# A decoder layer on one core: the prompt attention's software pipeline with one step less of lag, and the exponential ahead of the copies on ScalarE

### What does this kernel compute?

```python
s = jnp.einsum('bthgd,bchd->bhgtc', q, kc, preferred_element_type=jnp.float32) * ATTN_SCALE
s = jnp.where(mask, s, -jnp.inf)
m = jnp.max(s, axis=-1, keepdims=True)
...
e = jnp.exp(s - m)
p = e / jnp.maximum(jnp.sum(e, axis=-1, keepdims=True), jnp.finfo(jnp.float32).tiny)
o = jnp.einsum('bhgtc,bchd->bthgd', p, vc.astype(jnp.float32))
...
o_b = g[:, :, 0] * o_cmp + g[:, :, 1] * o_sel + g[:, :, 2] * o_win
```

```python
blk = rows[:, idx] + pe[:, None, :]
...
return jax.nn.gelu(blk @ w1) @ w2
```

### What does the change do?

The weights are turned two steps behind the scores instead of three, and the value product follows three steps behind instead of four, so that 32 units take 35 steps instead of 36; these are spread over the same 24 slots. On ScalarE the exponentials of unit v now stand ahead of the copy of the turned weights and of the output copy of the same step. The wait for the second compressed unit stands at step 3 instead of step 4. VectorE's and GpSimd's code stays as it is.

```diff
-        STEPS = NU + 4
+        STEPS = NU + 3
         SLOTS = 2 * (NK - 2)
...
                 for v in prompt_steps(u, h):
                     if v == 0:
                         pe.wait_ge(s["cmp_done"], 1)
-                    if v == 4:
+                    if v == 3:
                         pe.wait_ge(s["cmp_done"], 2)
                     if v < NU:
                         p_scores(v)
-                    if 3 <= v < NU + 3:
-                        p_turn(v - 3)
-                    if v >= 4:
-                        p_pv(v - 4)
+                    if 2 <= v < NU + 2:
+                        p_turn(v - 2)
+                    if v >= 3:
+                        p_pv(v - 3)
...
             def prompt(u, h):
                 for v in prompt_steps(u, h):
-                    if 3 <= v < NU + 3:
-                        p_out(v - 3)
-                    if v >= 4 and PUNITS[v - 4][2] in ("A", "win"):
-                        p_OT(v - 4)
                     if v < NU:
                         p_exp(v)
+                    if 2 <= v < NU + 2:
+                        p_out(v - 2)
+                    if v >= 3 and PUNITS[v - 3][2] in ("A", "win"):
+                        p_OT(v - 3)
```

### What did one profiled run look like?

How to read it: one execution, slowest core, us unless ns; L and a number is a source line. 1 busy time by engine, 2 the same in 40 slices (tenths; PEclk the granted TensorE clock), 3 DMA queues, 4 the chain that set the end, 5 groups by cost and what they waited for, 6 DMA issues and landing times.

```text
span 1351.4 us, 26192 instructions
## 1 busy us (share of the span) xinstructions
PE 1309.7 (97%) x8743; PEld 1109.4 (82%) x8744; DVE 947.8 (70%) x2189; ACT 592.9 (44%) x1050; POOL 277.3 (21%) x491
## 2 busy tenths in 40 slices
PE   9999999989989999989999999999999999999996
PEld 6879988865554767879997988898889889888985
DVE  4462444355642299989987878888887888888886
ACT  4422887634441211114334545544554444445453
POOL 0003322100000177621111111111221121212101
PEclk9998999999999999999998999999999999999998
DMA  7847776679974266768947999999889999998962
GB/s 247 260 144 233 262 270 228 220 298 384 406 315 164 64 240 215 237 211 218 286 139 260 317 318 315 313 313 322 310 311 318 316 310 314 322 315 308 318 197 90
DMA packets 157471, 359.06 MB, mean 266 GB/s; under 512 B 50514, under 2 KB 92178, under 8 KB 153682
## 3 DMA queue, kind: packets, MB, share of 16 engines
q1 hardware_dynamic: 126258, 241.21, 52.3%
q0 software_dynamic: 24512, 110.84, 23.5%
q10 hardware_dynamic: 6624, 6.03, 1.4%
HBM read 341.82 MB, written 53.35 MB: 292 GB/s over the span
## 4 chain that ended last, share of the span: by engine, by line
PE 49%; DVE 4%; issue 2%; DVEq 1%; ACT 0%; POOLq 0%; POOL 0%; ACTq 0%
PE psum L1704 25%; PE psum L1694 7%; PE psum L1693 7%; PE psum L1692 7%; PE psum L1717 2%; PE psum L1214 2%; DVE gated_i L1848 2%; DVE v_lo L1861 0%; DVEq L1848 0%; DVE OT L1844 0%; ACT v_hi L1772 0%; DVE ln_bn L1154 0%; DVE x L1149 0%; DVE gated_lo L1897 0%; DVE x L1169 0%
## 5 line engine op out<-in xcount | busy, mean ns | idle before, releaser
L1694 PE MATMUL psum<-x_hi,u_lo 128*128 128x256 f32 x760 | 215.1, 283 | 0.0
L1693 PE MATMUL psum<-x_lo,u_hi 128*128 128x256 f32 x760 | 215.0, 283 | 0.0
L1692 PE MATMUL psum<-x_hi,u_hi 128*128 128x256 f32 x760 | 214.7, 282 | 0.0
L1861 DVE TENSOR_TENSOR v_lo<-big,v_hi 128x1024 fp32r<-128x1024 f32 x128 | 156.7, 1224 | 35.9 <-ACT v_hi L1772 35.8
L1772 ACT ACTIVATE v_hi<-big 128x1024 fp32r<-128x1024 f32 x128 | 135.3, 1057 | 82.6 <-PE psum L1704 80.4
L1704 PE MATMUL psum<-v_hi,gated_hi 128*128 128x512 f32 x512 | 160.8, 396 | 3.3 <-DVE gated_lo L1897 3.3
L1704 PE MATMUL psum<-v_lo,gated_hi 128*128 128x512 f32 x512 | 159.3, 392 | 0.0
L1704 PE MATMUL psum<-v_hi,gated_lo 128*128 128x512 f32 x512 | 158.9, 392 | 0.0
L1692 PEld LDWEIGHTS psum<-x_hi,u_hi 128*128 128x128 f32 x760 | 145.5, 191 | 3.7
L1693 PEld LDWEIGHTS psum<-x_lo,u_hi 128*128 128x128 f32 x760 | 145.5, 191 | 3.7
L1694 PEld LDWEIGHTS psum<-x_hi,u_lo 128*128 128x128 f32 x760 | 145.5, 191 | 0.0
(11 more groups left out here) (303 smaller groups left out, 2299.2 us busy)
## 6 DMA issues: line engine op xcount, KB each, us to landing
big<-in_peer_v SPq DMA_DIRECT2D x128, 512.0 KB, 4.9
big<-in_peer_u SPq DMA_DIRECT2D x116, 512.0 KB, 5.0
big<-in_a_k SPq DMA_DIRECT2D x8, 2048.0 KB, 12.2
w_then_a_vals<-in_a_v SPq DMA_DIRECT2D x8, 2048.0 KB
keep_ak<-in_a_k POOLq DMA_DIRECT2D x32, 508.0 KB, 5.7
keep_av<-in_a_v POOLq DMA_DIRECT2D x24, 512.0 KB, 5.8
sel_pages<-in_sel_pool SPq DMA_DIRECT2D x64, 128.0 KB, 6.3
wq_ring<-in_peer_wq SPq DMA_DIRECT2D x16, 512.0 KB, 4.4
```

The lines of the kernel that those rows point to most:

```text
L1692: pe.matmul(H[:, 0:SEQ], uh[:, q, kc], x1h[:, k, :], start=(k == 0), stop=False)
L1693: pe.matmul(H[:, 0:SEQ], uh[:, q, kc], x1l[:, k, :], start=False, stop=False)
L1694: mm = pe.matmul(H[:, 0:SEQ], ul[:, q, kc], x1h[:, k, :], start=False, stop=(k == KD - 1))
L1861: ve.tensor_tensor(vl[:, q], vs[:, q], vh[:, q].bitcast(F32), ALU.subtract).then_inc(s["v_lo"], 1)
```

### What were the times without the change?

| | |
|---|---|
| median of 3 runs | 1351.95 us |
| the profiled execution: time, span | 1353.31 us, 1351.4 us |
| PE (TensorE) busy | 1309.7 us, 97% |
| DVE (VectorE) busy | 947.8 us, 70% |
| ACT (ScalarE) busy | 592.9 us, 44% |
| POOL (GpSimd) busy | 277.3 us, 21% |
| granted TensorE clock, mean | 0.991 |
| compression matmuls (L498), 1024 | 129.7 us busy, 0.8 us idle before |

### What happened to the run time?

Change in run time: +1.0%.

The changed kernel takes 1364.81 us, the median of 4 runs (1363.80 to 1368.99), against 1351.91 us before: a ratio of 1.0100, with a 95% interval of 1.0085 to 1.0116. It is slower by 12.9 us; 1361.0 us was predicted. The profiled execution took 1363.77 us, with a span of 1361.7 us.

The account below looks back on a forecast made before the run. The prediction took TensorE as setting the pace. Five large double slots (about 5.7 us) and five 128-key ones (1.0 each) gave about 10.5 us, less 1 us made good: 1361.0 us, between 1356.0 and 1365.0.

Parts of the forecast that it names:

- TensorE sets the pace, and the change saves no work: From 130 to 272 us TensorE is busy 141.75 of 142 us; one step less saves no matmul, copy or byte.
- Slots with one step are safe: Slots with a single step read only what the slot before made, a compression half in between; no loss.
- The shorter lag makes the value product wait for the copy: In double slots the second value product needs ScalarE's first-step copy, behind exponentials: 5.0 us chain against 3.73, about 1.3 more.
- The turn's wait for its weights ends within the copy's chain: In double slots the turn of v-1 waits for same-slot weights, but ends within the copy's chain; nothing added.
- The slot that began with a compressed unit: One of the five large double slots, said to lose little.
- The growth of the slots with two steps: Eleven of 24 slots are double; the last loses nothing, the other ten lose about 10.5 us together.
- the large slots: Five large double slots, about 5.7 us in sum; a 256-key one grows by about 1.3 us.
- the 128-key ones: Five 128-key double slots, with both chain and work shorter, lose an estimated 1.0 us each.
- The addition: Summing the losses of the double slots to about 10.5 us, less 1 us, for a forecast of 1361.0 us.
- About 1 us is made good behind the stage: Behind the slots TensorE stays nearly full, so little is made good; 1 us was taken off.

### Why the direction was right and the size too small

**Main cause.** The pipeline steps stand in slots, one behind each compression half. In nine of the eleven slots in which two steps follow each other directly, TensorE now waits, about 1.2 us on average (11.1 us in all). With the shorter lag the second step's turn (transpose) needs weights that VectorE normalises only behind the mask and maximum of the first step's new scores. With the new order on ScalarE the second step's value product needs a copy that stands behind the first step's exponentials. A slot with 256 keys and the same work as one before took 5.07 us instead of 3.73 us. TensorE was the busiest engine there (141.75 of 142 us busy before, 133.10 after), so the waits lengthen the kernel. Pulling the two steps of such slots apart, with half a compression half between them and the lag and ScalarE's order as changed, brought the kernel back to 1351.55 us, a ratio of 1.0000 (0.9989 to 1.0011). TensorE's granted clock was lower behind one of the waits as well, which by estimate makes up about 2 of the 12.9 us (1.6 in the profiled execution).

**TensorE sets the pace, and the change saves no work: right.** The busy times of TensorE, VectorE and ScalarE differ by less than 3 us between the two kernels. A version with the shorter lag, ScalarE's old order and the normalising first on VectorE, and so with neither of the waits, took 1350.71 us, a ratio of 0.9996 (0.9987 to 1.0006). One step less is worth nothing measurable.

**Slots with one step are safe: right.** TensorE's new waits for VectorE and ScalarE stand only in slots with two.

**The shorter lag makes the value product wait for the copy: the wait is right, its cause is not.** The prediction says that the value product "now" needs the copy made in the slot's first step. It needed that before as well: the value product is one step behind the turn in both kernels. What is new is that ScalarE makes the copy behind the exponentials. With only ScalarE's order changed, and the old lag, the kernel took 1363.31 us, 11.9 us more, and the new waits were all at the value product, for ScalarE. Taking that order back out of the changed kernel gave back 5.5 us (1364.81 to 1359.31 us); taking the shorter lag back out gave 1.5 us (to 1363.31 us), which the spread of four executions does not tell from nothing.

**The turn's wait for its weights ends within the copy's chain, so that it does not count: right for most slots, wrong where a compressed unit stood behind a full one of 256 keys.** With the lag shortened and ScalarE's order left alone, the kernel took 1359.31 us, 7.9 us more, and the new waits were all at the turn, for VectorE. Either edit is a cause; together they cost 12.9 us because the waits overlap. In most slots the value product's wait ends last, as forecast. Where the second step was a compressed unit behind a full one of 256 keys, the turn's wait decided: the scores are short, TensorE came early and waited 1.15 us, and the slot took 4.83 us with both edits and 4.80 with the lag alone. The slot that began with a compressed unit and has a 256-key unit behind it had no such wait (221.51 to 225.21 us), as forecast.

**The growth of the slots with two steps, forecast as 10.5 us: nearly right in sum, and partly by luck.** From the first prompt scores (128.9 us before, 128.2 after) to the last small matmuls of the stage (286.9 and 298.9), the stage grew by 12.7 us. One compression half in it ran partly at a lower granted clock and took 5.28 us instead of 3.65; the other 11.1 us are the slots. The prediction has 5.7 us for the large slots, those with 256-key units, and 5.0 for the 128-key ones. The version with the shorter lag and neither wait has the same pairs of steps, so it shows what each slot takes without waits. Against it the five large slots grew by 1.34, 0, 1.35, 0.91 and 1.14 us, 4.7 in sum, and the five 128-key ones by 0.95 to 1.7 us, 6.4 in sum. The one was put 1 us too high and the other 1.4 us too low.

**The addition: wrong.** 5.7 and 5.0 are 10.7 us and not 10.5, and less the 1 us taken off they give 9.7 us and 1361.6 us. The forecast of 1361.0 us stands 0.6 us below its own terms.

**About 1 us is made good behind the stage: wrong, one of the two steps that failed.** The delay of 12.0 us at the end of the stage stood unchanged at the next three landmarks: the sample attention's last output turns (403.7 and 415.6 us), the output projection (405.1 and 417.1), and the first expert matmuls (706.9 and 718.8). In the two stretches between, TensorE is busy for 108 of 119 us and 292 of 300 us, the same in both kernels. First and last start of the expert matmuls, before and after:

```profile
L1692 PE MATMUL psum<-x_hi,u_hi x760: 277/283/364, 706.9 to 1332.4; 128*128 128x256 f32 x190
...
L1692 PE MATMUL psum<-x_hi,u_hi x760: 277/283/364, 718.8 to 1342.8; 128*128 128x256 f32 x190
```

In the profiled execution 1.5 us came back between these two starts, and there the granted clock differs: 0.78 and 0.54 in the two 5 us stretches from 710 us before, against 0.99 and 0.67 in the two from 720 us after. By these figures the kernel before lost an estimated 1.7 us more to the lower clock there than the changed one, enough for the 1.5 us, so it is no sign of slack.

**TensorE's clock was left out of the sum: the other step that failed, and the larger one.** In the slot that ends at 239.85 us TensorE waited 1.15 us; behind it its granted clock fell: 1.00 up to 240 us, 0.66 on average from 240 to 245. TensorE is back at the upper level (2.4 GHz) from 245 us on. A mean of 0.66 means, by estimate, about two thirds of those 5 us at the lower level (1.2 GHz), and the compression half in it took 1.6 us longer:

```profile
239.26 0.66 PE L557 MATMUL psum<-p_turned,h_keep 128*64 128x128 f32 x8
239.85 5.28 PEld L498 LDWEIGHTS psum<-cmp_pages,w_then_a_vals 128*128 128x128 f32 x32 [0.17 <-issue]
```

The Trainium skill ("TensorE: Matmul & The Clock Gate", Part 1) describes the throttled level as the default, which activity releases. This trace agrees in so far as the lower level came behind a stretch with an idle TensorE. Over 22 executions of the changed kernel the mean granted clock ran from 0.987 to 0.992, with times from 1369.0 down to 1362.6 us. The kernel before had 0.992 or 0.993 in 16 of its 19 executions, but it too fell to 0.988 once (1356.32 us). At an equal clock the two kernels are about 11 us apart: 1362.6 us for the changed one at 0.992, and a median of 1351.6 us for the one before at 0.992. That is an estimate, since only one execution of the changed kernel reached 0.992.

**The account in numbers.** The forecast was 9.05 us above the 1351.95 us it started from, and 12.9 us were measured. Of the 3.85 us between them, about 1.8 are the clock (1.6 us in the profiled execution, some 2 us over all), 1.0 is what was taken off and did not come back, 0.6 is the addition, and 0.4 is the slots. So of the 12.9 us about 11 are the waits themselves, and about 2 are clock. That the waits bring the lower clock is shown as far as this: of the six traces, the three with such waits have throttled stretches between 130 and 272 us, and the three without have none.

### What carries over to other kernels?

In a software pipeline over engines with queues in order, the distance that counted here was not the number of steps but the time between two steps of the engine that sets the pace; check the place where steps stand closest together, here the slots with two. Shortening the lag, or moving new work ahead of old work on a helper engine, was free where everything that the pace-setting engine needs next stood ahead of everything that hangs on what it has just produced. When a change makes two edits, ask of each wait which edit brings it. Where the waits fall on TensorE, allow in the sum for a lower clock behind them.

### What did the runs show of the hardware?

Some waits of 1.2 to 2 us on an otherwise full TensorE were followed by a throttled stretch. With ScalarE's order changed alone, a wait of 1.94 us (to 196.83 us) was followed by the next compression half at 5.28 us instead of 3.65. With the lag shortened alone, a wait of 1.15 us came in the 235 to 240 us stretch, and the granted clock was 0.87 in it and 0.79 in the next 5 us. The version with the two steps apart and the one with the normalising first on VectorE, which have no such waits, stayed at 1.00 from 130 to 272 us. Not every such wait was followed by one: the changed kernel had nine slots with waits and one throttled stretch in the stage, and its longest single wait (1.23 us, to 140.25 us) had a granted clock of 1.00 in the 10 us around and behind it. What decides it is left open.

ScalarE's function-table loads (1.28 us each, two in nearly every slot) did not lengthen the new waits. In the changed kernel the load starts as soon as ScalarE is free, ahead of the wait for the maximum, and is over before the maximum is there: in the slot from 251.29 us it ran from 251.40 to 252.68 us, and the exponential started at 253.91 us, behind the maximum. In the kernel before, where the copies stand ahead, the load can be the later one: in the slot from 201.94 us the maximum was ready at 204.53 us and the load at 205.61 us, which cost nothing, as TensorE did not wait for those exponentials. The Trainium skill ("ScalarE: Activation LUTs", What ACT_TABLE_LOAD costs) gives 1283 ns for the load, and the traces agree; they show the exponential starting behind the load without the further drain that the section adds (load at 197.71 us for 1.28 us, exponential at 199.00 us, in the kernel before).
